# Closing slots in a hand-planned two-block transformer kernel: narrow key/value chunk first, state, stick and gate stages one slot earlier

## The chip, the cores and the metric

One NeuronCore of a Trainium2 chip runs the whole program. The metric is the device time of one execution in microseconds (us), the median of the runs shown. "Faster" and "slower" are read against the kernel before, run on the same chip.

## The reference

Four transformer layers in two blocks, on a sequence of 256 tokens of width 2048, all in fp32. What matters here:

```
# layer 0 (even): sliding-window attention, 16 heads of 64, beside an HGRN2 recurrence, 8 heads of 128
aq, ak, av, ag, bq, bf, bi, bg = split(rmsnorm(x) @ w_in)
ya = sliding_window_attention(rope(rmsnorm(aq)), rope(rmsnorm(ak)), av, sinks) * silu(ag)
logf = logaddexp(log(max(lb, 1e-30)), log1p(-lb) + log_sigmoid(bf));  kin = -expm1(logf)
yb = rmsnorm(hgrn2_chunkwise(silu(bq), logf, kin, bi)) * silu(bg)
x = x + concat(ya, yb) @ w_out
# layer 1 (odd): stick-breaking attention, 16 heads of 128
z = q @ k.T * scale;  before = kpos < qpos
log1m = where(before, log_sigmoid(-z), 0)
rc = cumsum(log1m, reverse)            # exclusive, over the keys
o = where(before, exp(log_sigmoid(z) + rc), 0) @ v
x = x + (o * silu(g)) @ w_out
# layers 2 and 3 (second block): three dilated-window groups mixed by their softmax denominators;
# block attention; each with h = rms_norm(x) * (1 + scale) + shift, from a modulation c @ mod_w
```

The key/value columns of layer 0 are 256 wide (two key heads and two value heads of 64); every other chunk of a projection is 512 wide.

## The kernel before

**Units and slots.** All projections are one list of 808 *units*. A unit is one pair of 128-row blocks of the contraction and one chunk of 512 (or, for layer 0's key/value chunk, 256) output columns. Eight units make a chunk; 13 chunks are layer 0's input projection (units 0 to 103), 4 its output projection (104 to 135), 16 and 4 those of layer 1 (136 to 263, 264 to 295), and so on. fp32 accuracy comes from splitting each operand into a high and a low fp32r part and adding three products. For each unit SyncE loads 512 KB of weights into one of five `raw` buffers (L1590), ScalarE makes `w_hi` (L1051), VectorE, or GpSimd for a few units (`POOL_UNITS`, every third of 6 to 21 and of 95 to 134), makes `w_lo` (L1376, L1534), and TensorE multiplies (L794 to L796 in "token" form, 12 matmuls of 512 columns; L802 to L804 in "feature" form, 24 of 256). The split of unit n+3 stands in slot n, and ring waits (`unit_done`, four `w_hi`/`w_lo` buffers) hold it back until TensorE has finished unit n-1.

**The walk.** `Plan.at(slot, kind, ...)` puts each other piece of work into the slot of a unit. `number` sorts every slot by a fixed list of kinds (`ORDER`: ... split, mod, unit, evac, resid, sum, gate, hin, pv, av, ho, ex, zp, wm, tr, rc, hout, ..., hg_mm, hg_cross, keysT, queryT, qk, z, rot, dup, hg_soft, hg_exp, small ...), and each engine walks that one list in order and issues what is its own. Waits are in program order on each engine, so whatever stands behind a waiting instruction waits too.

**Layer 0.** `hin` (TensorE L929, ScalarE L1092, VectorE L1422) makes the normalised input of pair p in slot p-2. `kv` is followed by `rot` (key norm and rope, L1260 to L1295), `dup` (L1483) and `keysT` (L961). `hgrn_items` plans a group of four recurrence heads: four `hg_soft` stages (the decay's log-sigmoid: ScalarE L989 to L1008, VectorE L1308 to L1329, no TensorE work), then eight `hg_exp` stages every 2.5 slots (ScalarE L1019/L1020, VectorE L1334, GpSimd L1547 to L1554) with two `hg_mm` each (TensorE L885, VectorE L1343), then two `ho` outputs (ScalarE L1029 to L1033, VectorE L1351 to L1356, which ends with `hg_done`). `window_items` plans 16 softmax items of the sliding window (`qk` L817, `ex` L1109, `tr` L947/L1117, `pv` L842). All their TensorE results go through four banks of the tile `att`.

**Layer 1.** `stick_items` plans, for each of 16 heads, `z` (scores, TensorE L855/L856; ScalarE Abs, Exp, Ln at L1122, L1124, L1126), `zp` (three VectorE products, L1226, L1227, L1230, the last one masks `plus`), `rc` (cumulative sum as matmuls over `plus`, L861 to L863; VectorE L1234, ScalarE Exp L1130), `wm` (VectorE mask, L1237) and `av` (TensorE L867 to L869, VectorE copy L1241). Heads follow each other every 5 slots, from slots 161, 185, 209 and 233 in groups of four. `mod` items (VectorE L1448, one per loaded block of the modulation weights) stand in about every second slot of 144 to 285.

**Gates and outputs.** `gate` (VectorE L1472) multiplies the mixed heads by the silu chunk; `hout` (TensorE L938, ScalarE L1102, VectorE L1439) transposes and splits a pair of the result for the output projection. `halves` gives it the slot `max(ready + 2, free, before + 1)`.

In layer 0 the chunks run in the order f0, q0, kv, aq0, i0, aq1, f1, q1, i1, bg0, bg1, ag0, ag1: kv is units 16 to 23, aq0 24 to 31, q0 ends with 15, q1 with 63.

Of the kernel before, what the change touches and what calls it, by code (L numbers as in the profile page):

```python
# [234 lines left out]
def even_layer(plan, t):  # L235

    w = t["w_in_even"][0]
    kv = plan.chunk(0, 0, w, AK, "token", "slot", width=2 * A_KV * A_DIM, slot=0)
    f = [plan.chunk(0, 0, w, BF + g * CHUNK, "feature", "slot", slot=6, after_hgrn=g) for g in range(2)]
    q = [plan.chunk(0, 0, w, BQ + g * CHUNK, "feature", "slot", slot=7, func=ACT.Silu, after_hgrn=g) for g in range(2)]  # L240
    i = [plan.chunk(0, 0, w, BI + g * CHUNK, "token", "slot", slot=8, after_hgrn=g) for g in range(2)]
    aq = [plan.chunk(0, 0, w, AQ + g * CHUNK, "token", "slot", slot=3, after_rot=g + 1) for g in range(2)]
    bg = [plan.chunk(0, 0, w, BG + g * CHUNK, "token", "slot", slot=(3, 4)[g], func=ACT.Silu, col=1024 + g * CHUNK,
                     after_rot=3) for g in range(2)]
    ag = [plan.chunk(0, 0, w, AG + g * CHUNK, "token", "slot", slot=(3, 4)[g], func=ACT.Silu, col=g * CHUNK,
                     after_gate=g + 1) for g in range(2)]
    for c in (f[0], q[0], kv, aq[0], i[0], aq[1], f[1], q[1], i[1], bg[0], bg[1], ag[0], ag[1]):
        plan.run(c)
    return kv, f, q, i, aq, bg + ag

# [20 lines left out]
def hgrn_items(plan, group, start, step):  # L271
    s = start
    for stage in range(4):
        plan.at(s, "hg_soft", group=group, stage=stage)
        s += 2
    for n in range(len(LEVELS) + 1):
        at = int(s + 1 + n * step)
        plan.at(at, "hg_exp", group=group, stage=n)
        if n < len(LEVELS):
            for tile in range(TILES):  # L280
                plan.at(at + 2 + tile, "hg_mm", group=group, stage=n, tile=tile, banks=(3,))
        else:
            plan.at(at + 2, "hg_cross", group=group, banks=(3,))
    for tile in range(TILES):
        plan.at(at + 3 + tile, "hg_mm", group=group, stage=len(LEVELS) + 1, tile=tile, banks=(3,))
        plan.at(at + 5 + 2 * tile, "ho", group=group, tile=tile, banks=(3,))
    return at + 5 + 2 * (TILES - 1)
# [15 lines left out]
def stick_items(plan, group, start, step):  # L303
    for n in range(HPC):
        s = int(start + n * step)
        it = plan.at(s, "z", layer=1, group=group, head=group * HPC + n, banks=(n % 2,), t_banks=(2,), o_bank=3)
        plan.at(s + 1, "zp", item=it)
        plan.at(s + 3, "rc", item=it)
        plan.at(s + 4, "wm", item=it)
        plan.at(s + 6, "av", item=it)  # L310
    return s + 6


def gates(plan, chunks, done):
# [9 lines left out]
def halves(plan, layer, outs, gated, out_order, boundary, h):  # L324


    first = min(u.n for u in plan.units if u.chunk.phase == 2 * layer)
    last_in = {u.pair: u.n for u in plan.units if u.chunk.phase == 2 * layer}
    last_out = {u.pair: u.n for u in plan.units if u.chunk.phase == 2 * layer + 1}
    for p in range(PAIRS):  # L330
        slot = boundary if p < HEAD_PAIRS else first + p - HEAD_PAIRS
        m = len(h["last"])
        plan.at(slot, "hin", layer=layer, pair=p, n=m, banks=(m % 4,), h_free=h["last"][m - H_RING] + 1 if m >= H_RING else 0)
        h["index"][2 * layer, p] = m
        h["last"].append(last_in[p])
    ready = {}
    for i, ch in enumerate(outs):
        for j in range(2):
            ready[ch.col // 256 + j] = (gated[i], i)
    before = 0  # L340
    for p in out_order:
        m = len(h["last"])
        free = h["last"][m - H_RING] + 1 if m >= H_RING else 0
        slot = max(ready[p][0] + 2, free, before + 1)
        before = slot
        assert slot < min(u.n for u in plan.units if u.chunk.phase == 2 * layer + 1 and u.pair == p), (layer, p, slot)
        plan.at(slot, "hout", layer=layer, pair=p, n=m, banks=(2 + m % 2,), h_free=free,
                ready=layer * 4 + ready[p][1] + 1)
        h["index"][2 * layer + 1, p] = m
        h["last"].append(last_out[p])  # L350
# [16 lines left out]
def make_plan(t, s):  # L367
    plan = Plan()
    h = {"index": {}, "last": []}
    ends = []  # L370

    kv, f, q, i, aq, zs = even_layer(plan, t)
    order = [4, 5, 6, 7, 0, 1, 2, 3]
    outs = out_projection(plan, 0, t["w_out_even"][0], order)
# [2 lines left out]
    for stage in range(1, 3):  # L377
        plan.at(kv.last + 1 + stage, "rot", group=2, stage=stage)
    plan.at(kv.last + 4, "dup")
    plan.at(kv.last + 7, "keysT", banks=(0,))  # L380
    e, done = 0, []
    for g in range(2):
        e = hgrn_items(plan, g, max(q[g].last + 2, e + 1), 2.5)
        done.append(e)
# [9 lines left out]
    gated = gates(plan, zs, done)  # L394
    ends.append(outs[-1].last)
    halves(plan, 0, zs, gated, order, -1, h)

    w = t["w_in_odd"][0]
    qkv, zs = [], []
    for g in range(4):  # L400
        a = 3 * (g % 2)
        c0 = g * CHUNK
        free = max(0, (g - 1) * HPC)
# [5 lines left out]
    for g in range(4):  # L409
        zs.append(plan.chunk(1, 2, w, 3 * D + g * CHUNK, "token", "slot", slot=6 + g % 2, func=ACT.Silu, col=g * CHUNK,  # L410
                             after_gate=4 + g - 1 if g > 1 else 0))
        plan.run(zs[-1])
    outs = out_projection(plan, 1, t["w_out_odd"][0], range(PAIRS))
    done = [stick_items(plan, g, qkv[g][2].last + 2, 5) for g in range(4)]
    plan.slot_of.update({(1, g, key): c.slot for g in range(4) for key, c in zip("qkv", qkv[g])})
    plan.ready.update({(1, g): qkv[g][-1] for g in range(4)})
    gated = gates(plan, zs, done)
    halves(plan, 1, zs, gated, range(PAIRS), ends[-1], h)
    ends.append(outs[-1].last)
    plan.at(outs[0].last, "masks")  # L420
# [3 lines left out]
    for g in range(4):  # L424
        qkv.append([])
        for k in range(9):
            form = "token" if k % 3 == 2 else "feature"
            free = HPC * TILES * ((j - 11) // 9 + 1) if j >= 11 else 0
            c = plan.chunk(2, 4, w, k * D + g * CHUNK, form, "slot", slot=j % 11, after_pv=32 + free if free else 0)
# [10 lines left out]
    done = [soft_items(plan, 2, g, qkv[g][-1].last + 2, 2.5) for g in range(4)]  # L440
    gated = gates(plan, zs, done)
    halves(plan, 2, zs, gated, range(PAIRS), ends[-1], h)
    ends.append(outs[-1].last)

    w = t["b_w_in_2"][0]
    qkv, zs = [], []
    for g in range(4):
        a = 3 * (g % 2)
        c0 = g * CHUNK
        free = 64 + (g - 1) * HPC * TILES if g > 1 else 0  # L450
# [17 lines left out]
    a, b, c, d = ends  # L468
# [1130 lines left out]
def two_blocks_kernel(nc, t, out):  # L1599
    with ExitStack() as ctx:  # L1600
        m = Memory(nc, ctx)
        s = Signals(nc, ctx)
        plan = make_plan(t, s)
        block = ctx.enter_context(nc.Block())

        @block.sync
        def _(sp):
            sync_program(sp, m, s, plan, t, out)

        @block.tensor  # L1610
        def _(pe):
            tensor_program(pe, m, s, plan)

        @block.scalar
        def _(act):
            scalar_program(act, m, s, plan, t)

        @block.vector
        def _(dve):
            vector_program(dve, m, s, plan)  # L1620

        @block.gpsimd
        def _(pool):
            gpsimd_program(pool, m, s, plan, t)
# [23 lines left out]
```

## Time and profile before

| what | value |
|---|---|
| median of the runs | 2658.68 us (2657.93 to 2665.14, three runs) |
| the profiled execution | 2665.14 us, span 2663.3 us |
| TensorE (PE) matmul busy | 2571.1 us, 97% of the span |
| PE weight load busy | 2318.7 us, 87% |
| VectorE (DVE) busy | 1610.9 us, 60% |
| ScalarE (ACT) busy | 1261.4 us, 47% |
| GpSimd (POOL) busy | 134.3 us, 5%, nearly all of it in the first fifth |
| read from HBM | 527.41 MB, mean 199 GB/s |

The span is the profiled time of the program's instructions; 1.8 us of that execution's own time lie around it. Busy shares are sums over the whole span, while the stages have different limits: units 0 to 135 (layer 0) take the first 535 us, layer 1 goes on to 1047 us, layer 2 to 2162 us and layer 3 to the end. "Idle before" of an engine names the instruction whose semaphore came last. The granted clock is that of TensorE, 1.0 for 2.4 GHz and 0.5 for 1.2 GHz.

### The profile page before, as it was taken

To read this page: it belongs to the slowest core of one execution; us is meant where nothing else is said; L and a number is where in the kernel's file an instruction comes from. 1 tells how busy PE (TensorE), PEld (TensorE's weight loads), DVE (VectorE), ACT (ScalarE), POOL (GpSimd) and SP (SyncE) were. 2 spreads that over 40 slices of the span, in tenths; PEclk is the share of its full clock that TensorE was granted. 3 is DMA by queue.
4 is the path that set the end of the run, shared out by engine and by line. 5 is a ranking of instruction groups with operands and counts; after the bars stand their busy time and mean duration, and the time that the engine had idled before them with its cause. 6 is when DMAs were issued, how large, how long until landed. Compare 5 with 4: busy or idle time off the path is not lost.

```text
span 2663.3 us, 38495 instructions
## 1 busy us (share of the span) xinstructions
PE 2571.1 (97%) x16085; PEld 2318.7 (87%) x16085; DVE 1610.9 (60%) x1954; ACT 1261.4 (47%) x1586; POOL 134.3 (5%) x92
## 2 busy tenths in 40 slices
PE   7799999999999998999999999999999989999997
PEld 7778777799998887999999999999988889999886
DVE  4676775466756774666555664565565566666655
ACT  5545755446555643444444443444444444444543
POOL 1220232200000000000000000000000000000000
PEclk9899999999999998999999999999999999999999
DMA  6443444567757784788567666757764547666653
GB/s 197 142 127 119 137 125 135 182 208 244 245 197 244 249 277 141 239 261 259 182 198 256 219 209 209 231 180 229 239 196 157 191 142 240 220 216 218 208 194 131
DMA packets 250463, 532.04 MB, mean 200 GB/s; under 512 B 16440, under 2 KB 18816, under 8 KB 250160
## 3 DMA queue, kind: packets, MB, share of 16 engines
q1 hardware_dynamic: 249232, 526.58, 61.4%
q0 software_dynamic: 896, 2.94, 0.3%
q8 instruction: 127, 2.08, 0.3%
q14 instruction: 48, 0.39, 0.0%
q10 hardware_dynamic: 160, 0.05, 0.0%
HBM read 527.41 MB, written 2.10 MB: 199 GB/s over the span
## 4 chain that ended last, share of the span: by engine, by line
PE 93%; DVE 3%; ACT 2%; issue 1%; DMA 0%; ACTq 0%; DVEq 0%
PE proj L794 15%; PE proj L796 15%; PE proj L795 15%; PE proj L802 13%; PE proj L803 13%; PE proj L804 13%; PE att L842 2%; PE att L825 2%; PE att L929 1%; PE att L885 1%; PE att L947 1%; PE att L975 1%; DVE w_lo L1376 1%; PE att L817 1%; PE att L938 1%
## 5 line engine op out<-in xcount | busy, mean ns | idle before, releaser
L1376 DVE TENSOR_TENSOR w_lo<-raw,w_hi 128x1024 fp32r<-128x1024 f32 (+1 forms) x788 | 972.4, 1236 | 729.4 <-ACT w_hi L1051 727.0
L1051 ACT ACTIVATE w_hi<-raw 128x1024 fp32r<-128x1024 f32 x808 | 845.9, 1052 | 804.5 <-PE proj L796 428.0
L802 PE MATMUL proj<-h_hi,w_hi 128*128 128x256 f32 x2816 | 812.3, 288 | 3.1 <-issue 2.0
L804 PE MATMUL proj<-h_hi,w_lo 128*128 128x256 f32 x2816 | 798.6, 284 | 0.0
L803 PE MATMUL proj<-h_lo,w_hi 128*128 128x256 f32 x2816 | 798.4, 284 | 0.0
L794 PE MATMUL proj<-w_hi,h_hi 128*128 128x512 f32 (+1 forms) x1824 | 733.2, 402 | 4.9 <-POOL w_lo L1534 4.5
L796 PE MATMUL proj<-w_hi,h_lo 128*128 128x512 f32 (+1 forms) x1824 | 713.1, 391 | 0.0
L795 PE MATMUL proj<-w_lo,h_hi 128*128 128x512 f32 (+1 forms) x1824 | 712.2, 390 | 0.0
L802 PEld LDWEIGHTS proj<-h_hi,w_hi 128*128 128x128 f32 x2816 | 542.1, 193 | 7.6 <-issue 4.6
L803 PEld LDWEIGHTS proj<-h_lo,w_hi 128*128 128x128 f32 x2816 | 542.1, 193 | 1.1
L804 PEld LDWEIGHTS proj<-h_hi,w_lo 128*128 128x128 f32 x2816 | 541.5, 192 | 0.0
L794 PEld LDWEIGHTS proj<-w_hi,h_hi 128*128 128x128 f32 x1824 | 346.5, 190 | 77.3 <-POOL w_lo L1534 4.7
L796 PEld LDWEIGHTS proj<-w_hi,h_lo 128*128 128x128 f32 x1824 | 345.8, 190 | 73.8
L795 PEld LDWEIGHTS proj<-w_lo,h_hi 128*128 128x128 f32 x1824 | 346.7, 190 | 67.3 <-issue 1.4
L1448 DVE SCALAR_TENSOR_TENSOR mod_acc<-raw,vec,mod_acc 128x1024 f32<-128x1024 f32 x192 | 245.5, 1279 | 0.0
L1117 ACT ACTIVATE work_b<-att 128x384 f32<-128x384 f32 (+1 forms) x64 | 31.4, 491 | 136.0 <-PE att L947 136.0
L1066 ACT ACTIVATE slot<-proj 128x1024 f32<-128x1024 f32 (+1 forms) x85 | 85.6, 1007 | 0.2
L1560 POOL MEMSET mod_acc<- 128x2048 f32 x6 | 10.8, 1804 | 1356.7 <-PE att L975 1026.4
L1192 DVE SCALAR_TENSOR_TENSOR work_a<-masks,att 128x384 f32<-128x384 f32 (+1 forms) x64 | 35.4, 553 | 61.5 <-PE att L825 61.4
L1111 ACT ACTIVATE work_a<-work_a,stats 128x384 f32<-128x384 f32 (+1 forms) x64 | 39.3, 615 | 61.4 <-DVE stats L1199 61.4
L929 PE MATMUL att<-work_a,x_res 128*128 128x128 f32 x256 | 40.3, 313 | 26.2 <-DVE work_a L1411 26.2
L929 PEld LDWEIGHTS att<-work_a,x_res 128*128 128x128 f32 x256 | 37.5, 226 | 27.6 <-issue 19.9
(197 smaller groups left out, 1466.1 us busy)
## 6 DMA issues: line engine op xcount, KB each, us to landing
raw<-in_a_w_in SPq DMA_DIRECT2D x320, 512.0 KB, 4.5
raw<-in_mod_w SPq DMA_DIRECT2D x192, 512.0 KB, 4.3
raw<-in_w_in_odd SPq DMA_DIRECT2D x128, 512.0 KB, 4.2
raw<-in_b_w_in SPq DMA_DIRECT2D x128, 512.0 KB, 3.7
raw<-in_w_in_even SPq DMA_DIRECT2D x96, 512.0 KB, 3.6
raw<-in_w_out_even SPq DMA_DIRECT2D x32, 512.0 KB, 3.9
raw<-in_w_out_odd SPq DMA_DIRECT2D x32, 512.0 KB, 6.0
raw<-in_a_w_out SPq DMA_DIRECT2D x32, 512.0 KB, 3.9
```

Of the source, the lines that this page charges most:

```text
L794: pe.matmul(o, x_hi[:, xs], hi[:, kk, :], start=start, stop=False)
L795: pe.matmul(o, x_hi[:, xs], lo[:, kk, :], start=False, stop=False)
L796: done = pe.matmul(o, x_lo[:, xs], hi[:, kk, :], start=False, stop=stop)
L802: pe.matmul(o, hi[:, kk, ws], x_hi[:, xk], start=start and b % 2 == 0, stop=False)
L803: pe.matmul(o, hi[:, kk, ws], x_lo[:, xk], start=False, stop=False)
L804: done = pe.matmul(o, lo[:, kk, ws], x_hi[:, xk], start=False, stop=stop and b % 2 == 1)
L825: done = pe.matmul(m.bank(it.banks[0], g * keys, (g + 1) * keys), q, k, start=True, stop=True)
L929: done = pe.matmul(m.bank(it.banks[0], at, at + P), m.x_res[:, tile, k * P:(k + 1) * P], m.rstd_diag[:, tile, :], start=True, stop=True)
L1051: act.activation(m.w_hi[u.n % SPLIT_N][:, 0:size], m.raw[i][:, 0:size], ACT.Copy).then_inc(s.hi_ready, 1)
L1066: act.activation(dst, src, c.func, scale=c.scale).then_inc(s.evac_done, 1)
L1376: dve.tensor_tensor(m.w_lo[ring][:, 0:size], m.raw[i][:, 0:size], m.w_hi[ring][:, 0:size].bitcast(F32), ALU.subtract).then_inc(s.lo_dve, 1)
L1448: dve.scalar_tensor_tensor(out=acc, in0=m.raw[i][:, :], scalar=m.col(V_C + it.k), in1=acc, op0=ALU.mult, op1=ALU.add).then_inc(s.mod_done, 1)
```

## The change

Five edits of the plan; no instruction is added or dropped, and no shape changes.

1. Layer 0's chunk order: kv goes from third to first. f0 and q0 move eight units back each; from aq0 on all chunks keep their units.
2. `hgrn_items`: the four `hg_soft` stages stand in successive slots, not in every second one. All that follows in the group comes four slots earlier, seen from its start.
3. `stick_items`: `rc` one slot after `zp`, not two (slot +2, was +3); `wm` +3 (was +4); `av` +4 (was +6).
4. `halves`: `hout` may come one slot after its gate, not two.
5. `keysT` two slots earlier after kv (+5, was +7).

```diff
-    for c in (f[0], q[0], kv, aq[0], i[0], aq[1], f[1], q[1], i[1], bg[0], bg[1], ag[0], ag[1]):
+    for c in (kv, f[0], q[0], aq[0], i[0], aq[1], f[1], q[1], i[1], bg[0], bg[1], ag[0], ag[1]):
...
         plan.at(s, "hg_soft", group=group, stage=stage)
-        s += 2
+        s += 1
...
-        plan.at(s + 3, "rc", item=it)
-        plan.at(s + 4, "wm", item=it)
-        plan.at(s + 6, "av", item=it)
-    return s + 6
+        plan.at(s + 2, "rc", item=it)
+        plan.at(s + 3, "wm", item=it)
+        plan.at(s + 4, "av", item=it)
+    return s + 4
...
-        slot = max(ready[p][0] + 2, free, before + 1)
+        slot = max(ready[p][0] + 1, free, before + 1)
...
-    plan.at(kv.last + 7, "keysT", banks=(0,))
+    plan.at(kv.last + 5, "keysT", banks=(0,))
```

## Rows read from the trace of the kernel before

**Rows 1.** The page: the chain that ended last, by engine.
```profile
PE 93%; DVE 3%; ACT 2%; issue 1%; DMA 0%; ACTq 0%; DVEq 0%
```

**Rows 2.** Waits of PE, 21 to 525 us: who for whom, us, times, longest.
```profile
PE att L885 <- DVE work_a L1334: 8.8, 1, 8.8
PE att L842 <- ACT mod_acc L1117: 5.9, 3, 4.9
PE att L885 <- DVE slot L1343: 5.8, 3, 2.5
PE att L938 <- DVE mixed L1216: 4.6, 2, 2.9
PE proj L794 <- POOL w_lo L1534: 4.5, 1, 4.5
```

**Rows 3.** Stretches: us, busy PE, PEld, DVE, ACT, POOL, granted clock, DMA share, GB/s.
```profile
50.28:73.32 23.04, 23.04 (x194) 23.04 (x193) 7.51 (x13) 10.97 (x14) 6.71 (x4) 1.00 0.40 125
454.40:519.68 65.28, 65.28 (x289) 54.05 (x288) 29.79 (x26) 27.39 (x30) 20.20 (x10) 1.00 0.60 194
...
606.00:758.00 152.00, 152.00 (x1082) 143.58 (x1082) 105.09 (x119) 90.19 (x102) 0.00 (x0) 1.00 0.73 243
```

**Rows 4.** Stretches at half clock, same columns.
```profile
109.38:119.60 10.22, 5.24 (x16) 4.52 (x17) 9.71 (x15) 0.47 (x1) 3.64 (x3) 0.50 0.44 122
...
426.82:430.20 3.38, 3.38 (x9) 2.56 (x8) 1.85 (x2) 0.85 (x1) 0.00 (x0) 0.50 0.74 243
```

**Rows 5.** Timeline of ACT, 76.5 to 98 us: start, us, engine, line.
```profile
80.42 1.28 ACT L993 ACT_TABLE_LOAD   x1
81.71 1.06 ACT L993 ACTIVATE slot<-slot 128x1024 f32<-128x1024 f32 x1
...
87.55 1.69 ACT L1002 ACTIVATE slot<-slot,lb_vec 128x256 f32<-128x256 f32 x4
```

**Rows 6.** Timeline of DVE, 102 to 118 us.
```profile
103.60 1.56 DVE L1292 TENSOR_TENSOR slot<-slot,gate_row 128x64 f32<-128x64 f32 x1
```

**Rows 7.** Timeline of ACT, 203 to 215 us.
```profile
212.07 0.31 ACT L1136 ACTIVATE head_sums<-head_sums,fixed 128x16 f32<-128x16 f32 x1 [3.11 <-DVE head_sums L1262]
```

**Rows 8.** Timelines of PE and DVE, 608 to 628 us: the first stick item.
```profile
611.90 0.38 PE L856 MATMUL att<-slot 128*128 128x128 f32 x2
...
616.19 1.23 DVE L1376 TENSOR_TENSOR w_lo<-raw,w_hi 128x1024 fp32r<-128x1024 f32 x1 [5.02 <-ACT w_hi L1051]
617.33 1.28 DVE L1448 SCALAR_TENSOR_TENSOR mod_acc<-raw,vec,mod_acc 128x1024 f32<-128x1024 f32 x1
...
619.46 0.55 DVE L1230 TENSOR_TENSOR work_a<-work_a,masks 128x384 f32<-128x384 f32 x1
...
620.75 0.38 PE L861 MATMUL att<-work_a,masks 128*128 128x128 f32 x2
...
626.62 0.55 DVE L1237 TENSOR_TENSOR work_b<-work_b,masks 128x384 f32<-128x384 f32 x1
```

**Rows 9.** Timelines of PE and DVE, 624 to 636 us: the second stick item.
```profile
627.82 0.38 PE L856 MATMUL att<-slot 128*128 128x128 f32 x2
...
633.24 0.42 DVE L1241 COPY mixed<-att 128x256 f32<-128x256 f32 x1
...
634.51 0.55 DVE L1230 TENSOR_TENSOR work_a<-work_a,masks 128x384 f32<-128x384 f32 x1
```

**Rows 10.** Timelines of PE and DVE, 892 to 916 us: the last stick item.
```profile
896.46 0.38 PE L856 MATMUL att<-slot 128*128 128x128 f32 x2
...
905.14 0.55 DVE L1230 TENSOR_TENSOR work_a<-work_a,masks 128x384 f32<-128x384 f32 x1
```

**Rows 11.** Timelines of all engines, 15 to 22 us, and of POOL, 56 to 66 us.
```profile
17.44 3.50 DVE L1376 TENSOR_TENSOR w_lo<-raw,w_hi 128x1024 fp32r<-128x1024 f32 x3 [0.47 <-ACT w_hi L1051]
...
56.29 2.41 POOL L1534 TENSOR_TENSOR w_lo<-raw,w_hi 128x1024 fp32r<-128x1024 f32 x1 [7.28 <-ACT w_hi L1051]
```

## The prediction

> **What bounds the kernel now.** I read the chain that ended last first. TensorE holds 93% of it [rows 1], so a change counts only where it makes TensorE wait less or more, or changes its clock. Next, TensorE's waits by stretch. Those of layer 0 (21 to 525 us) come to 35.0 us in ten rows, of which five stand in [rows 2]. Between 600 and 925 us, all of layer 1's attention, the same view is empty, and a stretch there shows TensorE busy throughout [rows 3]. The time that could be won therefore lies in layer 0, and whatever edit 3 does in layer 1 starts from a stage with no wait to remove. Last, the granted clock: after some of layer 0's gaps TensorE runs at half speed. Five stretches are so (two in [rows 4], the others 85.48 to 88.88, 146.92 to 150.30 and 215.20 to 222.00). Half of TensorE's busy time in them is lost: 1.7, 2.6, 1.7, 3.1 and 1.7 us, 10.8 together. Layer 0 thus loses 46 us, which bounds any gain.
>
> For slack I use a unit's length at full clock: 23.04/8 = 2.88 us in feature form, 65.28/24 = 2.72 us in token form [rows 3]. The splits run three units ahead, so ScalarE and VectorE may be some 8 us late less the 2.3 us of one split (1.06 and 1.23) before TensorE stands.
>
> **The change, part by part: layer 0.**
> *Start, edit 1.* Three `w_lo` of full width, 3.50 us [rows 11], stand ahead of the first `h_lo` on VectorE. With kv first they are half as wide, 1.75 us less, but then ScalarE's `h_hi` comes last. I take -1.0 us (0 to -1.75).
> *The wait for w_lo at unit 21, 4.5 us, and its half clock, 1.7.* kv units last 1.44 us, too short to hide the soft chain's first stage, which stood in their slots. Afterwards kv runs beside `hin` at the start, and the chain beside aq0's 2.72 us units. Gone: -6.2.
> *The first hg_mm, 8.8 us, with half clock 2.6 and 0.4 in front.* VectorE's L1334 stood behind two key rotations, and their small operations took 1.56 us for 64 columns while GpSimd worked [rows 6]. These rotations move from slots 25 and 26 to 9 and 10; the chain's products move from slot 26 to 30. Gone: -11.8.
> *The soft chain in four slots (edit 2).* From the start of unit 24 ScalarE has a split 1.06, a table load 1.28 with q0's copy 1.03, a split, then Abs, Exp, Ln, Exp, four Abs, Exp, Ln = 6 x 1.06 + 1.69 and four loads of 1.28 [rows 5], with three splits between: 20.8 us. VectorE then needs 1.9 for L1327/L1329 and 1.23 for unit 32's `w_lo`: 23.9. TensorE wants that unit after 8 x 2.72 = 21.8. So +2.1 (0 to 6) in group 0; in group 1 window items lengthen the slots, +0.5, and its last stage no longer delays the score product at slot 73, which waited 1.2.
> *Table loads, row and rule.* The load and the function behind it follow each other without a pause: 80.42 + 1.28 = 81.70, and the next starts at 81.71 [rows 5]. The Trainium skill, "ScalarE: Activation LUTs", section "What ACT_TABLE_LOAD costs", charges a drain of about 1.38 us to each switch beside the 1.28 of the load. By it the five loads above would end 6.9 us later and the packed chain would cost 9 us in place of 2.1. The row shows no drain, so the sum goes by the row.
> *Key rotation at slots 8 to 12 (edits 1, 5).* It now follows `small`, and its Ln and Exp wait for VectorE. Unit 12's `w_lo` is GpSimd's, 2.41 us [rows 11]. I find unit 12 ready 1.5 us late: +1.5 (0 to 4). `keysT` itself is hidden: keys are first read at slot 40.
> *Query rotation, slots 32 to 36.* L885's waits for L1343, 5.8 us [rows 2], come of VectorE's load there, which stays. The recurrence is one slot ahead of its old phase, with stage 1 now behind the rotation's ScalarE wait: +1.1 (-4 to +4).
> *Slots 48 to 52.* The first `ho` and the second rotation began in one slot; ScalarE stood 3.11 us for VectorE [rows 7] and two gaps of TensorE followed, together 5.6 us (most of L842's 5.9 [rows 2]), with 3.1 of half clock. `ho` moves from 48 and 50 to 52 and 54. Some 3.7 us of waits stay: -5.0 (-8.7 to 0).
> *Gates and hout.* Gates of slot 99 (two at once) move to 95 and 96 and the first `hout` from 101 to 97; hout at 82, which waited for bank 2, moves to 81. L938's waits go, 4.6 [rows 2], with 1.7 of half clock; shared banks take back 0.8: -5.5.
> Layer 0: -1.0 - 6.2 - 11.8 + 2.1 + 0.5 - 1.2 + 1.5 + 1.1 - 5.0 - 5.5 = **-25.5 us** (-15 to -35).
>
> **Layer 1 (edit 3).** `rc` on TensorE needs `plus`, which L1230 writes. I take both sides of that race from three items.
> *Product.* From the last z matmul (start plus 0.38) to the end of L1230: 612.28 to 620.01 = 7.7 us with a `mod` in the zp slot [rows 8], 628.20 to 635.06 = 6.9 without [rows 9]. All of it is queue: VectorE stood 5.02 us for a `w_hi` behind ScalarE's Ln [rows 8]. Where a head precedes, its av copy, 0.42, lay in it [rows 9] and moves away, worth 0.33: 6.5 us remain.
> *TensorE.* In the first item three units lie between z and rc: 620.75 - 612.28 = 8.5 us. Two take 5.6; in token form 5.3. The av matmuls, 0.6 us, leave this stretch too. `rc` then waits for the difference: 0.95 in feature form without `mod`, 2.15 with; 1.25 and 2.4 in token form; 3.2 for the last item, whose product ended 8.9 us after z (896.84 to 905.69) [rows 10] behind a Silu copy. By the slot arithmetic of `modulation` the counts are 6, 3, 1, 5 and 1: 5.7 + 6.5 + 1.25 + 12.0 + 3.2 = **28.6 us** in 16 waits.
> *av.* From rc's end to the end of L1237 were 621.79 to 627.17 = 5.4 us [rows 8]. Two units give 5.4 to 5.7 where four gave over 11. Some items miss by a few tenths: +2.5 (0 to 6). One `hout`, at 242, meets `av` on bank 3: +0.7. Behind `rc` TensorE's next units have their splits already, so nothing else is late; what ScalarE does meanwhile is wait for L1234, as before.
> *Clock.* No trace of before shows gaps of this kind in such a series. Of layer 0's isolated gaps between 2 and 3 us (2.5, 2.0, 2.9) two ended beside a half-clock stretch of 3.4 us [rows 4]. Nine of the new gaps are over 2 us. Bounds are none, 0, and all nine, 9 x 1.7 = 15; I take four, +7: in layer 0 it was two of three, and those three were a little longer (2.5 on average) than the nine will be (2.3).
> Layer 1: 28.6 + 2.5 + 0.7 + 7 = **+38.8 us** (+26 to +50).
>
> **Layers 2 and 3.** Only `hout` one slot earlier; it leaves one bank wait of 0.4 and finds its gate ready (1.06 split, 1.28 load, 1.03 copy, 1.23 gate = 4.6 us against two units, 5.4): -0.4 (-1 to +1.5).
>
> **Sum.** -25.5 + 38.8 - 0.4 = +12.9 us on the profiled execution's 2665.1, so 2678. That execution is 6.5 us above the median of 2658.7; the forecast against the median is 2671, +0.5%.
>
> **Rivals.**
> *Wash.* Layer 0 gives its full 33 and the clock never falls in layer 1 (+32): within 3 us of before, 2658. For it: the clock term is the least sure. Against: it needs both ends together.
> *Faster.* `plus` is in time. VectorE has 5.02 idle us before that split [rows 8]; if w_hi of the next unit got ahead of Abs, Exp and Ln, z to product would be under 5.4 and rc would not wait. Layer 1 then costs about 3: -22, 2636. It decides (over 8 us faster) once the 16 waits average under 0.8 us and no clock is lost. Against: ScalarE issues in program order, and split n+4 stands in the slot after z.
> *Much slower.* The packed soft chain makes TensorE stand 6 us in each group, the key rotation 4, so layer 0 gives only 15, and the clock falls after every gap, layer 1 +47: +32, 2690. For it: ScalarE has 20.8 us of work in slots that last 4 x 2.72, and every table load lies on that chain. (With the drain of the Trainium skill, "ScalarE: Activation LUTs", section "What ACT_TABLE_LOAD costs", the chain alone would bring this case.) Against: no pause behind a load [rows 5], and three units of lead.
> *No effect.* TensorE's order hardly matters since it is busy throughout: within 2 us. Against: the 8.8 us gap has a queue as its cause that edit 1 empties.
>
> **How the numbers follow.** Forecast 0.55, wash 0.20, faster 0.12, much slower 0.11, no effect 0.02. The measurement tells 0.3%, 8 us, from no change. The forecast's own range is +3 to +25; of its 0.55 I count 0.47 above 8 us. Slower: 0.47 + 0.11 = 0.58; same: 0.08 + 0.20 + 0.02 = 0.30; faster 0.12. The range leaves out the faster case and the upper half of much slower, 0.17: 2652 to 2692.
>
> **What would show it.** In the new trace: 16 waits of PE L861 for DVE L1230, about 29 us, longest near 3.2; a few of L867 for L1237; half clock between 600 and 925 us beyond the one stretch at 764.7 to 771.6 (mod_cols). Gone: L885 for L1334, 8.8; POOL's w_lo, 4.5. Layer 0's last unit ends some 25 us sooner, 1047 us (layer 1's end) comes about 13 later. Wrong if layer 1's waits stay under 16 us, or layer 0 gains under 10 or over 35.

## The result and the profile after: 1.6% slower

| | before | after |
|---|---|---|
| median of four runs | 2659.61 us (2657.93 to 2665.14) | 2703.72 us (2700.06 to 2703.92) |
| ratio | | 1.0156 [1.0144, 1.0168] |
| profiled execution, its span | 2665.1, 2663.3 us | 2701.6, 2699.8 us |

The direction was forecast, the size was not: 2671 us was predicted, 2652 to 2692 was the range. Between the two profiled executions lie 36.5 us where +12.9 was expected. That is less than the 44 us between the medians: of 76 more executions of the kernel before, 58 took 2657.8 to 2662.9 us at a granted clock of 0.986 and 18 took 2664.8 to 2668.1 at 0.982 or 0.983, and the profiled one belongs to the 18. The chain that ended last, from the page after; it answers [rows 1]:

```profile
PE 87%; DVE 6%; ACT 4%; issue 2%; DMA 0%; ACTq 0%; DVEq 0%
```

TensorE has lost six points of it to VectorE and ScalarE. (The plan adds no instruction, but ScalarE loads a table wherever its next function needs another one, and in the new order that is 92 times, not 90.) Next come TensorE's waits in layer 1 of the kernel after, 600 to 925 us (who for whom: us, times, longest). Before, this view had no row.

```profile
PE att L861 <- DVE work_a L1230: 25.0, 15, 2.4
PE att L938 <- DVE mixed L1241: 2.3, 1, 2.3
```

A sixteenth wait of L861, 2.5 us, follows at the last head. Here is the first head, VectorE's timeline after; the lines answer to [rows 8], which had the same 5.02 us of idle time and the same split in front:

```profile
610.81 1.22 DVE L1376 TENSOR_TENSOR w_lo<-raw,w_hi 128x1024 fp32r<-128x1024 f32 x1 [5.02 <-ACT w_hi L1051]
611.96 1.28 DVE L1448 SCALAR_TENSOR_TENSOR mod_acc<-raw,vec,mod_acc 128x1024 f32<-128x1024 f32 x1
...
614.08 0.55 DVE L1230 TENSOR_TENSOR work_a<-work_a,masks 128x384 f32<-128x384 f32 x1
```

and TensorE's, where the gap now stands in front of L861:

```profile
606.53 0.38 PE L856 MATMUL att<-slot 128*128 128x128 f32 x2
...
614.68 0.49 PE L861 MATMUL att<-work_a,masks 128*128 128x128 f32 x2 [2.02 <-DVE work_a L1230]
```

From 606.91 (the end of the z matmuls) to 614.63 (the end of L1230) are 7.7 us. TensorE had two units of other work for that time. After some of these gaps the clock falls to half, as in [rows 4]. The stretch behind this one:

```profile
615.00:618.40 3.40, 3.40 (x17) 3.23 (x16) 1.32 (x2) 1.37 (x2) 0.00 (x0) 0.51 0.87 285
```

Six such stretches of 3.4 us lie in the attention part of layer 1 (615, 673, 721, 875, 905, 919 us), where before there was one of 6.8. Five of them stand beside a product wait of over 2 us (nine of the sixteen are that long, and the seven of 0.9 to 1.2 us brought none), and the one at 905 beside the 2.3 us wait of `hout` (L938).

Layer 0 is the surprise. TensorE's waits there after, 20 to 520 us, answer to [rows 2]:

```profile
PE att L885 <- DVE slot L1343: 9.5, 3, 5.1
PE att L961 <- DVE slot L1483: 3.9, 1, 3.9
PE att L947 <- ACT mod_acc L1109: 3.2, 3, 1.7
PE att L938 <- DVE mixed L1216: 2.1, 2, 1.7
PE att L842 <- ACT mod_acc L1117: 2.0, 3, 1.2
```

The 8.8 us for L1334, the 4.5 for GpSimd's `w_lo` and the 4.9 for L1117 are gone. The waits for L1343 grew from 5.8 to 9.5, and 3.9 us for `dup` are new.

The accounts of the two traces, between the starts of units. "Lost" is TensorE's idle time plus half of its busy time at half clock.

| units | length before, after | lost before | lost after | change | predicted |
|---|---|---|---|---|---|
| 0 to 23 | 69.2, 70.9 | 4.5 + 1.7 | 5.1 + 1.7 | +0.6 | -4.7 |
| 24 to 31 | 38.0, 23.6 | 9.1 + 2.6 | 1.4 + 0 | -10.3 | -9.7 |
| 32 to 39 | 36.4, 45.3 | 5.8 + 1.7 | 10.0 + 5.2 | +7.7 | +1.1 |
| 40 to 56 | 77.2, 76.3 | 5.7 + 3.1 | 2.9 + 1.7 | -4.2 | -5.0 |
| 57 to 135 | 289.6, 290.2 | 14.9 + 3.6 | 13.6 + 5.0 | +0.1 | -6.2 |
| layer 1 | 515.2, 555.0 | 6.8 + 8.9 | 36.4 + 15.4 | +36.2 | +38.8 |

The rest is the start (-1.1, predicted -1.0) and a slightly larger busy sum (+2.0 in layer 0, +3.5 in layer 1). By its ends layer 0 took 5.2 us less (predicted 25.5), layer 1 took 39.8 more (38.8), and everything behind it 1.9 more (-0.4).

How far such a difference can be trusted is seen from other traces. The plan of layer 0 before stands unchanged in the run with edit 3 alone: from its first unit it lasts 510.4 us here and 513.3 there. The plan of layer 0 after stands in three more runs: 506.3 us here, 505.1 to 506.8 there. So layer 0 did gain, 4 to 8 us, and not 25. In units 32 to 39 that plan takes 44.5 to 45.4 us in the same traces, and 42.8 and 45.5 in two with `keysT` at its old place. Half clock makes the difference, 1.7 to 5.6 us, while the idle time is 9.8 to 10.8 in all six.

Two places of layer 0 carry the difference. The first is slots 9 to 12 in the timeline of all engines after; it answers to [rows 6]:

```profile
48.34 0.22 DVE L1289 TENSOR_TENSOR slot<-slot,gate_row 128x64 f32<-128x64 f32 x1
...
48.54 2.39 POOL L1534 TENSOR_TENSOR w_lo<-raw,w_hi 128x1024 fp32r<-128x1024 f32 x1 [9.08 <-ACT w_hi L1051]
...
48.59 2.42 DVE L1291 TENSOR_TENSOR slot<-slot 128x64 f32<-128x64 f32 x1
...
50.94 0.21 DVE L1292 TENSOR_TENSOR slot<-slot,gate_row 128x64 f32<-128x64 f32 x1
...
51.51 3.41 POOL L1534 TENSOR_TENSOR w_lo<-raw,w_hi 128x1024 fp32r<-128x1024 f32 x1 [0.57 <-ACT w_hi L1051]
...
52.60 2.46 DVE L1272 TENSOR_TENSOR slot<-slot,head_sums 128x128 f32<-128x128 f32 x1
...
57.62 0.35 DVE L1483 COPY slot<-slot 128x128 f32<-128x128 f32 x2
```

A VectorE operation on 64 columns takes 0.22 us, or 2.42 when a GpSimd `w_lo` has begun 0.05 us before it: it ends 0.08 us behind GpSimd's. The key rotation meets two of these (2.42 and 2.46), and `keysT`, now two slots earlier, waits 3.90 us for `dup`. The Trainium skill, "SBUF — State Buffer", section "SBUF: two separate sides", says that a VectorE operation with two SBUF inputs and a GpSimd one that reads SBUF share a pair of ports as an exclusive lock: whichever starts first holds it for its whole instruction and the other blocks. The two rows at 48.54 and 48.59 agree with it.

The second place is slots 32 to 34, ScalarE after; it answers to [rows 7]:

```profile
119.38 1.28 ACT L1136 ACT_TABLE_LOAD   x1
125.24 0.31 ACT L1136 ACTIVATE head_sums<-head_sums,fixed 128x16 f32<-128x16 f32 x1 [4.58 <-DVE head_sums L1262]
125.56 1.28 ACT L1139 ACT_TABLE_LOAD   x1
126.86 0.21 ACT L1139 ACTIVATE head_sums<-head_sums 128x16 f32<-128x16 f32 x1
126.98 0.64 ACT L1019 ACTIVATE work_b<-slot 128x512 f32<-128x512 f32 x1
```

VectorE is late with the head sums of the query rotation, because its two `w_lo` beside GpSimd's L1552 and L1554 took 4.36 us from 117.54. ScalarE stands, with the recurrence's exponentials (L1019) of stage 1 behind it, and TensorE waits 5.05 us for L1343 before the score product (L885) at 131.6. Over units 32 to 39 VectorE is busy for 37.2 us and GpSimd for 20.8, where before it was 31.9 and 13.8.

### The profile page after: what moved, and what is told of

The parts are those of the page before. It is cut to its first block, busy times and chain, and to the rows that moved or that the text cites. A ratio compares the mean times of both kernels' runs of the same rounds, so it can differ in the third digit from the quotient of the medians.

```text
span 2699.8 us, 38496 instructions
## 1 busy us (share of the span) xinstructions
PE 2584.3 (96%) x16085; PEld 2323.9 (86%) x16085; DVE 1614.2 (60%) x1954; ACT 1265.5 (47%) x1588; POOL 139.9 (5%) x92
## 4 chain that ended last, share of the span: by engine, by line
PE 87%; DVE 6%; ACT 4%; issue 2%; DMA 0%; ACTq 0%; DVEq 0%
PE proj L794 14%; PE proj L796 14%; PE proj L795 14%; PE proj L802 12%; PE proj L803 12%; PE proj L804 12%; PE att L842 2%; PE att L825 2%; DVE w_lo L1376 1%; PE att L929 1%; ACT w_hi L1051 1%; PE att L947 1%; PE att L885 1%; PE att L975 1%; DVE mod_acc L1448 1%
## 5 line engine op out<-in xcount | busy, mean ns | idle before, releaser
L1051 ACT ACTIVATE w_hi<-raw 128x1024 fp32r<-128x1024 f32 (+1 forms) x808 | 846.5, 1052 | 820.0 <-PE proj L796 439.4
L795 PEld LDWEIGHTS proj<-w_lo,h_hi 128*128 128x128 f32 x1824 | 347.9, 191 | 68.4 <-issue 1.4
L1117 ACT ACTIVATE work_b<-att 128x384 f32<-128x384 f32 (+1 forms) x64 | 31.5, 492 | 135.7 <-PE att L947 135.7
L1560 POOL MEMSET mod_acc<- 128x2048 f32 x6 | 10.8, 1806 | 1378.4 <-PE att L975 1047.8
L929 PEld LDWEIGHTS att<-work_a,x_res 128*128 128x128 f32 x256 | 37.4, 226 | 27.5 <-issue 19.8
```

Source lines behind the costliest of these rows:

```text
L795: pe.matmul(o, x_hi[:, xs], lo[:, kk, :], start=False, stop=False)
L929: done = pe.matmul(m.bank(it.banks[0], at, at + P), m.x_res[:, tile, k * P:(k + 1) * P], m.rstd_diag[:, tile, :], start=True, stop=True)
L1051: act.activation(m.w_hi[u.n % SPLIT_N][:, 0:size], m.raw[i][:, 0:size], ACT.Copy).then_inc(s.hi_ready, 1)
```

## The experiments

Fifteen kernels, each a few lines away from the kernel before or after. A ratio is to the kernel before, run in turn with it on the same chip, with its 95% interval.

### Which edit costs what

**Edit 3 alone.** The kernel before with `rc`, `wm`, `av` at +2, +3, +4.

> The kernel before with edit 3 alone (rc at +2, wm at +3, av at +4). Theory A (the whole loss is the 16 waits for the product plus, the bank wait of one hout and the half clock that follows gaps): layer 1 from its first unit to layer 2's first is 40 us longer than before (27.5 us of waits of L861, about 2 us of a hout, about 10 us of half clock), layer 0 unchanged to a tenth, total 2700 against 2660. Rival B (part of the loss in layer 1 needs the other edits, because they shift the stick items against the loads): 25 us or less. Rival C (more than edit 3 costs time: layer 0's edits lose too): the same +40 here, and the kernel with all edits but this one is slower than before.

2703.44 us, 1.0163 [1.0147, 1.0179]. Layer 1 takes 37.0 us longer than before in the trace, so theory A holds, if not to the microsecond. Waits of TensorE in its layer 1:

```profile
PE att L861 <- DVE work_a L1230: 27.5, 16, 2.5
PE att L867 <- DVE work_b L1237: 0.6, 1, 0.6
```

**All but edit 3.** The kernel after with `rc`, `wm`, `av` at +3, +4, +6.

> All edits but edit 3. Theory A: layer 0's first 136 units end 5 us sooner than before, layers 1 to 3 as before except two or three short hout waits, total -3 to -5 us, a ratio of 0.998 to 0.999. Rival C (the edits of layer 0 cost time as well): above 1.003. The forecast on record had -25 us here, 0.990; its price for layer 0 would be right only if edit 3 disturbed layer 0, which nothing in the trace shows.

2660.95 us, 1.0001 [0.9991, 1.001]; TensorE's waits for other engines in layer 0 are those of the kernel after within 1.1 us a row. Edit 3 is thus the whole slowdown: +43 us added to the kernel before, and 2703.7 - 2661.0 = 43 taken away from the kernel after. The other four edits together are worth nothing, where 3 to 5 us of gain were expected. Some of layer 0's gain is lost again behind it, in two waits that the kernel before hasn't. The first, in layer 1, is this run's only one from 600 to 940 us:

```profile
PE att L938 <- DVE work_b L1234: 2.2, 1, 2.2
```

The second is in layer 3, here from the kernel after (960 to 2700 us):

```profile
PE att L938 <- DVE mixed L1216: 1.5, 1, 1.5
```

Both are `hout` standing for VectorE. The second is in all seven traces with edit 4, and in none of the ten without.

**Edit 2 alone.**

> The kernel before with edit 2 alone: the four hg_soft stages in slots 17 to 20, where the 1.44 us units of kv are. If ScalarE's chain of some 13 us is what counts there, the gap before unit 21 grows from 4.5 to 8 us or more, while the first hg_mm, now four slots earlier, waits for the same chain and for the key rotation: layer 0 within 6 us of before. If the packing itself is harmless and only the chunk order matters, the same total as before to 2 us. If the later stages, all four slots sooner, free layer 0's query rotation from them, 5 to 15 us faster.

2660.3 us, 1.0001 [0.9991, 1.001]. The packed soft chain on its own neither pays nor costs, as the second of the three cases had it. The stretches move both ways (units 24 to 31 35.0 us for 38.0, 40 to 47 38.7 for 33.3, 48 to 56 33.7 for 43.9), and layer 1 begins 2.8 us sooner. Edit 1 alone wasn't tried: with the soft chain in steps of two slots, f1's copy in slot 56 would wait for a recurrence output planned in slot 58.

**Edits 1 and 2, and edits 1, 2 and 4.** The kernel before with the first two edits; then with `hout` at `ready + 1` too.

```diff
-    for c in (f[0], q[0], kv, aq[0], ...
+    for c in (kv, f[0], q[0], aq[0], ...
-        s += 2
+        s += 1
```

> The kernel before with kv first and the soft chain in steps of one slot, keysT 7 slots after kv, hout two slots after its gate. It sets edits 1 and 2 apart from 4 and 5. Theory 'the key rotation costs at slots 8 to 16 by itself': units 8 to 16 at 29 to 31 us, first unit of layer 1 at 527 to 530, the whole within 3 us of the kernel before. Rival 'keysT and hout two slots earlier did it': units 8 to 16 at 25 us or less, or slots 48 to 92 shorter by over 3 us, and the whole at 2654 or less.

> Edits 1, 2 and 4 (no stick edit; keysT 7 slots after kv). The kernel with edits 1 and 2 alone took 2653.9 us, that with 1, 2, 4 and 5 took 2661.0. Theory 'edit 5 costs it': keysT two slots earlier puts TensorE's transposes in front of VectorE's finished duplicate, 3.9 us at slots 12 to 14 with 3.4 us more of half clock around; then this one is at 2653 to 2656, units 8 to 16 at 25.5 us. Rival 'edit 4 costs it': hout one slot earlier takes units 80 to 104 from 105.6 to over 107; then 2658 to 2661.

With two edits 2653.86 us, 0.9971 [0.996, 0.9981]; with edit 4 too 2654.81, 0.9973 [0.9963, 0.9983]. Units 8 to 15 take 25.5 us in both, against 30.1 with edit 5. TensorE's waits around them, 40 to 62 us, first all but edit 3:

```profile
PE att L961 <- DVE slot L1483: 3.9, 1, 3.9
PE proj L802 <- POOL w_lo L1534: 0.7, 1, 0.7
```

then edits 1, 2 and 4:

```profile
PE proj L802 <- DVE w_lo L1376: 0.8, 1, 0.8
PE proj L802 <- POOL w_lo L1534: 0.7, 1, 0.7
```

So in the order of adding: edits 1 and 2 -6.7 us (of which edit 2 alone nothing), edit 4 +1.0 (the intervals overlap, so no difference is shown), edit 5 +6.1, edit 3 +43. In the first of the two expectations above the theory was wrong and the rival right in the main: without edits 4 and 5 the key rotation costs little (25.5 us, just over the rival's 25) and the whole is under 2654. The second sets them apart as its theory said: it is `keysT`. Of edit 4 the two traces still show where it gives and takes, in TensorE's idle time: 1.7 us less in layer 0, 2.2 more in layer 1, 1.0 more behind it.

### Layer 1: is it the distance between writer and reader?

```diff
-        plan.at(s + 1, "zp", item=it)
+        plan.at(s, "zp", item=it)
```

The kernel after with this line; then with `av` at +6 as well.

> The changed kernel with one more edit: zp stands in the slot of its z (+0, not +1), so VectorE waits for ScalarE's Ln there and does the three products before the split and the modulation product of the next slot. Theory A (what delays plus is the queue on VectorE: a split behind ScalarE's Ln, then a mod): z to plus falls from 6.5 and 7.7 us to 2.9 + 1.6 = 4.6, under the 5.3 to 5.6 of two units, the 16 waits of L861 are gone, and with them the half clock: about 38 us faster than the changed kernel, 2662. Rival D (ScalarE's three functions with the table load set the time): the waits shrink to 1 us each but stay. Rival E (VectorE, blocked in that slot, delays the split of the next unit, and TensorE waits for L1376 instead): the waits change their name and the total stays above 2680.

> The changed kernel with zp in its item's own slot (not one later) and av six slots after it, as in the kernel before; rc and wm stay at +2 and +3. Theory 'each wait of the stick items is the slots between writer and reader': with zp early only 0.4 us of waits for the product were left, and 7.9 us of waits for av's probabilities; these go with av at +6, layer 1 ends some 40 us sooner than in the changed kernel, and the whole is 2660 to 2664. Rival 'the earlier zp has a price of its own' (VectorE and ScalarE hold back splits): 2668 to 2672 again.

`zp` early: 2672.81 us, 1.0048 [1.0029, 1.0067], 31 us faster than the kernel after, where theory A said 38. z to product is 4.4 us in 15 of the 16 items (4.6 expected). Its waits, 600 to 950 us:

```profile
PE att L867 <- DVE work_b L1237: 7.9, 9, 1.1
PE att L938 <- DVE mixed L1241: 2.3, 1, 2.3
PE att L938 <- DVE work_b L1234: 0.5, 1, 0.5
PE att L861 <- DVE work_a L1230: 0.4, 1, 0.4
```

27.5 us of waits became 0.4. With `zp` no longer the brake, `av` at +4 is one: 7.9 us. In the kernel after, whose `av` stands at the same +4, the wait at `rc` had covered that. With `av` back at +6: 2656.88 us, 0.9979 [0.9969, 0.9988], 3 us under what was expected, and no wait of TensorE between 600 and 925 us. `rc` and `wm` are as early as in the kernel after. Layer 1 takes 510.4 us, 44.6 less than after. The price of an early `zp` by itself, the rival, isn't there.

### Layer 0: who is late at slots 8 to 16 and 32 to 40?

**No GpSimd `w_lo` in the head**, on top of all but edit 3.

```diff
-POOL_UNITS = [*range(6, 24, 3), *range(95, 136, 3)]
+POOL_UNITS = [*range(95, 136, 3)]
```

> The changed kernel without its third edit (the stick items as before), and GpSimd does no w_lo of the head (units 6 to 21 go to VectorE). Theory 'shared with GpSimd': VectorE's key rotation at slots 8 to 12 is slow because GpSimd works beside it (2.4 us for operations that take 0.2 to 0.5 alone) and because unit 12 waits for GpSimd's own 2.4 us; then units 8 to 16 shrink from 30.1 us to 24 or less, and the whole to 2652 to 2656. Rival 'ScalarE's backlog': the key rotation waits for its Ln and Exp behind the soft chain, so the six w_lo of VectorE only add work: 30 us again, and 2660 or more.

2657.35 us, 0.9984 [0.9975, 0.9993], against 2660.95. Units 8 to 15 take 27.7 us, not 30.1 and not the 24 of the theory. The same VectorE operations, in its timeline:

```profile
51.66 0.22 DVE L1291 TENSOR_TENSOR slot<-slot 128x64 f32<-128x64 f32 x1
...
53.46 0.29 DVE L1272 TENSOR_TENSOR slot<-slot,head_sums 128x128 f32<-128x128 f32 x1
```

2.42 and 2.46 us are 0.22 and 0.29 again, but VectorE has six more splits of 1.22, and `keysT` still waits 2.6 us. So taking GpSimd away, with its splits put on VectorE, removes 1.3 of the 3.9 us of that wait; putting `keysT` back to +7, as seen above, removes all of it. The whole, 2657.35, is neither the theory's 2656 or less nor the rival's 2660 or more.

**A quarter of GpSimd's work in the recurrence**, on top of all but edit 3. This kernel leaves out three quarters of the columns of three GpSimd operations, so its result is not the reference's; it is there for the time alone.

> The changed kernel without its third edit, with GpSimd's product k and its two additions of the prefix sums on a quarter of their columns (three quarters of that computation are left out). Theory 'shared with GpSimd': the query rotation and the recurrence of slots 32 to 40 stand in each other's way on VectorE and GpSimd, so units 32 to 40 shrink from 44.5 us to 38 or less, and slots 48 to 57 by 2 or more too: about 2650. Rival 'order of the queues': VectorE's and ScalarE's own instructions in those slots, in their new order, make TensorE wait, and units 32 to 40 stay at 43 or more: 2658 to 2661.

2649.15 us, 0.995 [0.9933, 0.9966]. VectorE's splits in units 32 to 39, first with all of GpSimd's work, then with a quarter (count, busy us, mean ns):

```profile
L1376 DVE TENSOR_TENSOR w_lo<-raw,w_hi 128x1024 fp32r<-128x1024 f32 x10 | 15.5, 1562 | 3.0 <-ACT w_hi L1051 2.9
```

```profile
L1376 DVE TENSOR_TENSOR w_lo<-raw,w_hi 128x1024 fp32r<-128x1024 f32 x10 | 12.6, 1270 | 2.3 <-ACT w_hi L1051 2.3
```

and the same stretches by engine (us, then busy PE, PEld, DVE, ACT, POOL, clock, DMA share, GB/s):

```profile
115.80:160.30 44.50, 34.30 (x160) 27.97 (x161) 36.95 (x40) 18.01 (x23) 20.70 (x12) 0.88 0.41 122
```

```profile
117.50:152.20 34.70, 30.99 (x159) 26.10 (x160) 28.81 (x40) 17.96 (x24) 8.77 (x12) 0.95 0.50 152
```

The same 40 VectorE instructions take 8.1 us less, the stretch 9.8. GpSimd's work beside them thus makes VectorE's instructions longer, and TensorE waits for VectorE there. Slots 48 to 56 gained 1.5, not 2. The shorter operations of GpSimd also shorten the recurrence's own chain, so how much of the 9.8 us comes of VectorE's longer instructions and how much of that chain is not shown.

**Moving the rotation or the recurrence**, on top of edits 1 and 2 (2653.86 us, units 32 to 39 in 42.8 us).

```diff
-        r = aq[g].last + 1
+        r = aq[g].last + 2                        # rotations one slot later
...
-        e = hgrn_items(plan, g, max(q[g].last + 2, e + 1), 2.5)
+        e = hgrn_items(plan, g, max(q[g].last + 3, e + 1), 2.5)      # the other kernel
...
-        r = aq[g].last + 1
+        r = aq[g].last + (5 if g == 0 else 1)     # the third
```

> Edits 1 and 2, with each query rotation one slot later. In slot 32 ScalarE's Ln of the rotation stands 4.6 us for VectorE's head sums and the exponentials of the recurrence's stage 1 stand behind it. Theory 'this queue makes the wait': the exponentials now go ahead of the rotation in their slot, the 5.0 us wait of the score product at slot 34 goes (under 1.5 us left), units 32 to 40 shrink from 42.8 us to 38 or less, the whole to 2646 to 2650. Rival 'VectorE's sum of work in these slots': the wait only moves to a later score product, units 32 to 40 stay over 41, the whole within 2 us of 2654.

> Edits 1 and 2, with the soft chain and the whole recurrence one slot later, which gives back the slots that hg_exp has against the query rotation in the kernel before (exponentials at 31, 33, 36 and 38). Theory 'phase against the rotation': units 32 to 40 near the 36.4 us of the kernel before (35 to 39), at a price of up to 2 us elsewhere: 2646 to 2652. Rival 'the stage matters, not the phase' (stage 1 in place of stage 2 beside the rotation): units 32 to 40 at 41 or more and no gain over 2654.

> Edits 1 and 2 (2653.9 us), with the first query rotation four slots later: slots 36 to 40 in place of 32 to 36, with its transposes and the first group's window items also four slots later. Theory 'overlap of rotation and recurrence on VectorE': at slots 34 to 36 the score products wait under 1.5 us each, and the same 5 us show up again where the rotation now stands, at slots 36 to 41; units 32 to 48 together stay within 3 us of their 75.3 us. Rival 'what was late is ScalarE's head of the queue at slot 32 alone': the wait goes for good, units 32 to 48 take 71 us or less, and the whole 2650 or less.

| kernel | us | ratio | units 32 to 39 | 40 to 47 | longest wait |
|---|---|---|---|---|---|
| rotations one slot later | 2653.80 | 0.9965 [0.9952, 0.9978] | 43.2 | 32.0 | 4.7, slot 35 |
| recurrence one slot later | 2648.22 | 0.9948 [0.9929, 0.9968] | 43.5 | 32.4 | 6.5, slot 34 |
| first rotation four later | 2647.31 | 0.9944 [0.9925, 0.9963] | 35.5 | 32.9 | 2.6, slot 38 |

My reading of the queue, that the wait comes of the exponentials behind the rotation's Ln, fell with the first row: they went ahead, and the wait moved on from slot 34 to 35 at nearly its old size. 43.2 and 43.5 us are no change either: the same slots took 42.8 to 45.5 in the traces named above. The second kernel restores the old distance to the rotation and leaves the wait too; it is faster in the median, but its layer 0 ends where the other's did (519.9 and 519.6 us), and 3.4 us of the difference is a half-clock stretch of layer 2 that this trace doesn't have. The third takes the 5 us wait away: units 32 to 47 need 68.4 us in place of 75.3. Of these 6.9 us 4.8 are idle time; the other 2.0 are matmuls of the first group's items, which now stand later (315 matmuls there, not 328). Units 48 to 56 give 2.5 more. Then units 57 to 135 take 5.9 longer, 2.2 for those matmuls and 3.7 for idle time and half clock, so layer 0 ends only 3.8 us sooner, and of this kernel's lead too 3.5 us are the half-clock stretch of layer 2, which its trace lacks. Here the theory as I wrote it was wrong (the time doesn't come back where the rotation now stands, but part of it does further on), and the rival's number was right without its reason, since ScalarE still stands 5.33 us for L1262:

```profile
134.69 0.31 ACT L1136 ACTIVATE head_sums<-head_sums,fixed 128x16 f32<-128x16 f32 x1 [5.33 <-DVE head_sums L1262]
```

What is settled is that the query rotation beside the recurrence's first stages costs 4.8 us of waits in these slots, on a VectorE that GpSimd slows down, and that moving it away brings 3.8 us over layer 0. Why later stages bear the rotation better is open.

### A faster kernel

> Edits 1 and 2, the query rotations one slot later, and no w_lo on GpSimd in units 6 to 21. If both the contention at slots 8 to 16 and the queue at slot 32 are real and independent, units 8 to 16 take 24.5 us or less and units 32 to 40 38 or less: 2644 to 2649, ahead of both kernels by 10 us or more. If VectorE's load is what counts, nothing is won over the kernel with the rotations alone, or up to 3 us lost.

> Edits 1 and 2, the soft chain and recurrence one slot later (2648.2 us), and no w_lo on GpSimd in units 6 to 21. If the contention at slots 8 to 16 is independent of what follows, units 8 to 16 take 23.5 us in place of 25.5 and the whole 2645 to 2647; if VectorE's added six w_lo only make it later, 2648 or more.

> Edits 1 and 2, the first query rotation four slots later (2647.3 us with that), and no w_lo on GpSimd in units 6 to 21 (worth 2 to 3 us in the two pairs tried). If the two are independent: units 8 to 16 at 23.5 us, units 32 to 48 at 69 or less, the whole 2643 to 2646. If the later start of VectorE's chain brings back the wait at slots 34 to 38: 2647 or more.

Rotations one slot later and no `w_lo` on GpSimd in the head: 2649.53 us, 0.9953 [0.9935, 0.9971]; units 8 to 15 in 23.5 us, but 32 to 39 in 42.9, not 38. Recurrence later and no head: 2645.38, 0.9933 [0.9915, 0.9952]; units 8 to 15 again 23.5. First rotation four slots later and no head:

```diff
-POOL_UNITS = [*range(6, 24, 3), *range(95, 136, 3)]
+POOL_UNITS = [*range(95, 136, 3)]
...
-        r = aq[g].last + 1
+        r = aq[g].last + (5 if g == 0 else 1)
```

with edits 1 and 2: **2642.11 us, 0.9932 [0.9918, 0.9945]**, 18 us faster than the kernel before and 62 than the kernel after. Units 8 to 15 take 23.5 us, 32 to 47 68.5, and layer 1 begins at 513.9 us, not at 532.3. The two savings add up in these slots. In the total it can't be told so finely: against the same kernel with GpSimd's `w_lo` its trace has 4.7 us less in layer 1 and 3.6 more in layer 2, both of them half clock. Its chain that ended last:

```profile
PE 92%; DVE 3%; ACT 3%; issue 1%; POOL 0%; DMA 0%; ACTq 0%; DVEq 0%; POOLq 0%
```

## Why the prediction was wrong

By its own steps:

- *Layer 1, product against TensorE.* Held. 7.7 us from z to product with `mod`, 6.5 without, where 7.7 and 6.5 were worked out; 27.5 us in 16 waits against 28.6. The counts of 6, 3, 1 and 5 came out with 0.92, 2.0 to 2.1, 1.2 and 2.4 us each, and only the last item was off, 2.5 for 3.2. The run with early `zp` shows the cause and the run with edit 3 alone the size.
- *av.* Missed: 2.5 us was charged, none came. The two traces with early `zp` show why: 7.9 us of waits at `av` exist once `rc` doesn't wait. I had added two delays of one chain of which the first pays for the second.
- *hout at 242.* 2.3 us, not 0.7. It comes of edit 4: with edit 3 alone it isn't there, and without edit 3 it is 2.2.
- *Clock.* Six gaps brought half clock, not four; but the 6.8 us stretch at 765 is gone, so the account is +6.5 against +7.
- *Layer 1's total*, +39.8 for +38.8, is nearer than its parts. It also holds 3.5 us that no term had: the same matmuls, counted at full clock, take 499.6 us before and 503.1 after (502.8 with edit 3 alone, 500.1 with `zp` early and `av` late). Without it the parts come to 36.2.
- *Start, w_lo at unit 21, first hg_mm, soft chain, slots 48 to 52.* Held: -1.1 for -1.0; both waits gone; unit 32 waits 1.15 us, not 2.1; 4.2 us won in units 40 to 56 for 5.0. As in [rows 5] no pause follows a table load: 125.56 + 1.28 = 126.84, and the next function starts at 126.86. Had the drain of the Trainium skill, "ScalarE: Activation LUTs", section "What ACT_TABLE_LOAD costs", been on this chain, unit 32 could not have come 1.15 us late.
- *Layer 0's -25.5 us* is the step that failed; -5.2 was measured, under the 10 us that the prediction itself named as a sign of being wrong. Three of its terms are mis-sized:
  - *Query rotation, slots 32 to 36, +1.1:* +7.7 (units 32 to 39, idle time and clock). The prediction removed the collision of the key rotation with the first recurrence stages. For the query rotation it held that VectorE's load "stays" and that the recurrence only shifts by one slot of phase. But the chain starts eight units later and is four slots shorter, so other stages, the earlier ones, came into the slots of the query rotation, whose operations are four times as wide (512 and 256 columns for 128 and 64). VectorE's load there did not stay, it rose from 31.9 us to 37.2, GpSimd's from 13.8 to 20.8, and L1343's waits from 5.8 to 9.5. The run that gives back the old phase (43.5 us) shows that the phase was not what counted.
  - *Key rotation at slots 8 to 12, +1.5:* 3.9 us for `dup` and 0.7 for unit 12, with 1.7 of half clock: +6.3. I wrote that `keysT` is hidden since its result is first read at slot 40. Its reader has time, but TensorE itself stands in front of it until `dup` is done. Going back to +7 gives 6.1 us.
  - *Gates and hout, -5.5:* nothing. The old waits at slots 82 and 101 went, and the same kind stands at slots 93 to 99 (1.7, 0.8, 0.6, 1.7, 0.4 us) with two half-clock stretches, where one was. These five are in the trace with edits 1 and 2 alone as well, so edits 1 and 2 brought them, and edit 4 doesn't take them away.
  - The three are 17 of the 20.3 us. Another 2.0 are busy time at full clock (457.7 us before, 459.7 after), and they may be no effect of the change: the run with edit 3 alone, whose layer 0 is that of before, shows 459.8.
- *Layers 2 and 3:* +1.9 for -0.4, outside the stated -1 to +1.5. The bank wait of 0.4 did go, but `hout` one slot earlier now waits 1.5 us for VectorE's L1216 in layer 3, at unit 754, which the prediction didn't have.

In sum: 20.3 us of the 32.7 by which 2671 missed lie in layer 0, 1.0 in layer 1, 2.3 behind it, and 9.1 in the step from the profiled execution to the median: 7 taken off for before's trace, while the trace after turned out 2.1 below its own median. Of the rivals, "much slower" came nearest (key rotation 4 us, layer 0 gives little), but with the wrong places: the packed soft chain and a clock that falls after every gap had no part in it.

## What to carry to other kernels

When a stage moves, charge it for its new neighbours, not only credit it for leaving the old: here 6.2 us won at unit 21 and 10.3 in units 24 to 31 came back as 6.3 at slots 8 to 12 and 7.7 in units 32 to 39. A TensorE instruction that waits costs its wait even if nobody needs its result for a long time (`keysT` two slots early, 6.1 us). Writer and reader of one chain should move together: `rc` one slot earlier cost 43 us, with `zp` one slot earlier as well and `av` left alone it cost nothing. Before the parts of a sum are compared with one trace, look how far two traces of the same plan lie apart.

## What was not expected of the hardware

A VectorE operation of 0.22 us can last 2.42 us beside one GpSimd operation, and GpSimd's `w_lo` 3.41 us in place of 2.39 when VectorE has begun first; over units 32 to 39 GpSimd's full load made VectorE's splits 1.56 us each, a quarter of it 1.27.

Half-clock stretches far behind the change come and go: 6.8 us in layer 2, beginning between 1612 and 1674 us, is in eleven of the seventeen traces, whatever the edit, and missing in six, where units 296 to 647 take 1110 to 1111 us and not 1113 to 1115. Each is worth 3 us, which is as much as some of the edits studied here.
